# One unrolled stage for the input projection, the pooling mixer and the rest of the modulation, in place of two stages

## The chip, the cores and the metric

The kernel runs on one core of a Trainium2 chip. Its time is that of one execution on the device, in microseconds (us). PE is TensorE, ACT is ScalarE, DVE is VectorE, POOL is GpSimd, and SP is SyncE, whose queue issues nearly all DMAs here.

## The reference, cut to what matters

One layer of an encoder trunk is computed for 2048 rows of a new stream (the prompt) and for 16 new rows of each of 8 running streams, 2176 rows of 1024 in all.

```python
mod = silu(c) @ w_mod + b_mod                 # 6 groups of 1024 columns; w_mod is 1024 x 6144
h = rms_norm(x) * (1 + sc1) + sh1
proj = h @ w_in                               # u 256 | q 768 | k 768 | v 768 | f_logit 12
q, k = rms_norm(q) * q_gain, rms_norm(k) * k_gain      # per head of 64
logf = log_sigmoid(f_logit + b_f);  F = cumsum(logf)   # with the cached logf for the streams
pool_y = (window_sum(u, w) / count - u) @ w_pool       # four groups of 64 channels, windows 2, 4, 8, 16
att = forgetting_attention(q, k, v, F)
x = x + g1 * (concat(pool_y, att) @ w_out);  x = x + g2 * relu(rms_norm(x)*... @ w_up)**2 @ w_down
```

## The kernel before

Five stages run one after the other, with a barrier of all engines between: `modulation` (the first 2048 columns of mod), `projection`, `pooling`, `prompt_attention`, and `out_and_channel`. The change concerns `projection` and `pooling`.

In `projection` the rows are taken in blocks: block 0 has 5 tiles of 128 rows (four of the prompt, and the 8 streams as the fifth), blocks 1 to 3 have 4. Each tile is normalised (ACT, DVE), turned by PE into PSUM (`p_psx`, two buffers), and split into a high and a low part (`p_hT_hi` on ACT, `p_hT_lo` on DVE). The columns of `w_in` come in seven chunks, q q k k v v of 384 and `uf` of 268 (u and the 12 gate columns); a chunk's raw weights are split the same way (`p_whi` on ACT L453, `p_wlo` on DVE L525). A step is one chunk times one tile: 24 matmuls of PE (L632) into one of four PSUM banks (`p_psm`). PE may start step n when step n-4 has been taken from its bank. For q and k the taking is a chain that goes to and fro: ACT squares, DVE sums by head, ACT takes a root, DVE inverts and multiplies twice, ACT makes the high part of `p_split`, DVE the low part (L566, it signals `staged`), and SP stores. For v it is two copies of ACT and one subtraction of DVE. Each engine follows the same list of steps, `block_steps`, which puts the split of chunk c+1 behind the first step of chunk c. Blocks 1 and 2 are one loop body. u goes to DRAM by way of `p_nat`.

`pooling` loads u back, turns it with PE (L783), makes the window sums on DVE (L868 to L880) over all 2048 rows at once, multiplies them by `w_pool` (L810), turns the gates (L793) and sums them with a scan (L893), and multiplies the other 4096 columns of `w_mod` by silu(c): 16 pieces of 1 MB, three in flight (L93), 4 products of 512 columns each (L99).

Of the kernel before, what the change touches and what calls it, by code (L numbers as in the profile page):

```python
# [24 lines left out]
P = 128  # L25
D = 1024
# [176 lines left out]

HG = 6
QKV_W = HG * HD
UF_W = POOL + HEADS
CHUNKS = [("q", 0), ("q", 1), ("k", 0), ("k", 1), ("v", 0), ("v", 1), ("uf", 0)]
NCH = len(CHUNKS)
UF = NCH - 1


def tile_no(b, r):

    return tiles_before(b) + r


def tile_slot(b, r):
    return (r if isinstance(b, int) and b == 0 else TILES0 - TILES + r) % 2


def tile_half(b, r):

    return r // 2 if isinstance(b, int) and b == 0 else 2 * b + (1 + r) // 2


def step_taken(b, c, r):

    return not (isinstance(b, int) and b == 0 and c == 0 and r < 2)


def step_no(b, c, r):

    return NCH * tiles_before(b) + c * n_tiles(b) + r


def step_mod(b, c, r, n):

    first = 0 if isinstance(b, int) and b == 0 else NCH * (TILES0 - TILES)
    return (first + c * n_tiles(b) + r) % n


def step_half(b, c, r):

    if isinstance(b, int) and b == 0:
        return (c * TILES0 + r) // 2
    return b * (NCH * TILES // 2) + (NCH + c * TILES + r) // 2


def block_steps(b, following):


    R = n_tiles(b)
    for c in range(NCH):
        for r in range(R):
            yield "project", b, c, r
            if c == 0 and r == 0 and not (isinstance(b, int) and b == 0):
                yield "transpose", b, 0, TILES - 1
                yield "transposed", b, 0, TILES - 1
            if r == 0 and c + 1 < NCH:
                yield "weights", b, c + 1, 0  # L260
            if c == UF - 1 and following is not None:
                if r < 2:
                    yield "normalize", following, 0, r
                if r == 3:
                    yield "transpose", following, 0, 0
                    yield "transpose", following, 0, 1
                    yield "weights", following, 0, 0
            if c == UF and following is not None:
                if r < 2:
                    yield "transposed", following, 0, r  # L270
                    yield "normalize", following, 0, r + 2
                elif r == 3:
                    yield "transpose", following, 0, 2
                    yield "transposed", following, 0, 2


def projection(nc, t, sems):

    with ExitStack() as ctx:
# [3 lines left out]

        hT_hi = sb("p_hT_hi", [P, KT, TILES0 * P], F32R)
        hT_lo = sb("p_hT_lo", [P, KT, TILES0 * P], F32R)
        widths = [QKV_W, QKV_W, UF_W]
        raw = [sb(f"p_raw{i}", [P, KT, w]) for i, w in enumerate(widths)]
        w_hi = [sb(f"p_whi{i}", [P, KT, w], F32R) for i, w in enumerate(widths)]
        w_lo = [sb(f"p_wlo{i}", [P, KT, w], F32R) for i, w in enumerate(widths)]
        mod1 = sb("p_mod", [P, 2, 2 * D])  # L290
        shift1, scale1 = mod1[:, :, 0:D], mod1[:, :, D:2 * D]
# [6 lines left out]
        CONSTS = 1 + STREAMS + 3  # L298
# [7 lines left out]
        ps_x = [ctx.enter_context(nc.psum_tensor(f"p_psx{i}", [P, KT, P], F32)) for i in range(2)]  # L306
        ps_m = [ctx.enter_context(nc.psum_tensor(f"p_psm{i}", [P, 512], F32)) for i in range(4)]

        consts_in, ident0, ident_ready = sems("p_consts_in"), sems("p_ident0"), sems("p_ident_ready")
        consts_ready = sems("p_consts_ready")  # L310
        x_in = [sems(f"p_x_in{i}") for i in range(2)]
        squared, rms_ready, rstd_ready = sems("p_squared"), sems("p_rms_ready"), sems("p_rstd_ready")
        scaled, h_ready, hT_psum = sems("p_scaled"), sems("p_h_ready"), sems("p_hT_psum")
        hT_hi_ready, hT_ready = sems("p_hT_hi_ready"), sems("p_hT_ready")
        raw_in = [sems(f"p_raw_in{i}") for i in range(3)]
        w_hi_ready, w_ready, projected = sems("p_w_hi_ready"), sems("p_w_ready"), sems("p_projected")
        sq_ready, ss_ready, rmsh_ready, rh_ready = sems("p_sq_ready"), sems("p_ss_ready"), sems("p_rmsh_ready"), sems("p_rh_ready")
# [12 lines left out]
        def slot_taken(b, c):  # L330

            return not (isinstance(b, int) and b == 0 and (c < 2 or c == UF))

        def chunk_before(b, c):

            if 2 <= c < UF:
                return b * NCH + c - 2
            return b * NCH - (NCH - UF if c == UF else NCH - 4 - c)

        def steps_before(b, c):  # L340

# [10 lines left out]
        def _(sp):  # L352
            def load_x(b, r):
                s = tile_slot(b, r)
                if x_tile_taken(b, r):
                    sp.wait_ge(scaled, tile_no(b, r) - 1)
                if is_streams(b, r):
                    src = t["x_sample"].rearrange("b n d -> (b n) d")
                else:
                    src = t["x_prompt"][0, bass.ds(prompt_row(b, r), P), :]  # L360
                sp.dma_start(x[:, s, :], src).then_inc(x_in[s], 16)

            def load_weights(b, c):
                s = w_slot(c)
                if slot_taken(b, c):
                    sp.wait_ge(w_ready, chunk_before(b, c) + 1)
                kind, half = CHUNKS[c]
                w = t["w_in"][0].rearrange("(k p) n -> p k n", p=P)
                if kind == "uf":
                    sp.dma_start(raw[s][:, :, 0:POOL], w[:, :, 0:POOL]).then_inc(raw_in[s], 16)  # L370
                    sp.dma_start(raw[s][:, :, POOL:UF_W], w[:, :, IN_COLS - HEADS:IN_COLS]).then_inc(raw_in[s], 16)
                else:
                    col = POOL + "qkv".index(kind) * ATT + half * QKV_W
                    sp.dma_start(raw[s][:], w[:, :, col:col + QKV_W]).then_inc(raw_in[s], 16)

            def store(b, c, r):
                s = step_mod(b, c, r, 2)
                kind, half = CHUNKS[c]
                streams = is_streams(b, r)
                rows = slice(SEQ, ROWS) if streams else bass.ds(prompt_row(b, r), P)  # L380
                sp.wait_ge(staged, step_no(b, c, r) + 1)
                if kind == "uf":
                    for part in (slice(0, POOL // 2), slice(POOL // 2, POOL)):
                        sp.dma_start(t["u"][rows, part], nat[:, s, part]).then_inc(stored[s], 16)
                    return
                heads, cols = slice(half * HG, (half + 1) * HG), slice(half * QKV_W, (half + 1) * QKV_W)
                dst = t[kind + "_split"][rows, heads, :].bitcast(F32)
# [5 lines left out]
                sp.dma_start(dst, nat[:, s, :]).then_inc(stored[s], 16)  # L393

            load_x(0, 0)
            load_weights(0, 0)
            sp.dma_start(mod1[:, 0, :], t["mod"][0:1, 0:2 * D].broadcast_to([P, 2 * D])).then_inc(consts_in, 16)
            for s in range(STREAMS):
                sp.dma_start(mod1[NEW * s:NEW * (s + 1), 1, :],
                             t["mod"][1 + s:2 + s, 0:2 * D].broadcast_to([NEW, 2 * D])).then_inc(consts_in, 16)  # L400
            sp.dma_start(gain["q"][:], t["q_gain"].broadcast_to([P, HD])).then_inc(consts_in, 16)
# [1937 lines left out]
```

## Time and profile before

| | us |
|---|---|
| median of 3 runs (lowest, highest) | 3377.51 (3370.28, 3378.66) |
| the profiled execution: its time | 3375.69 |
| its span, first to last instruction | 3374.0 |
| PE, DVE, ACT busy | 3109.2, 2141.6, 1558.0 |
| first matmul of the projection | 67.61 |
| `pooling`, first DMA to the next stage's first DMA | 603.37 to 691.04 |

The span is the time from the first to the last instruction. A busy PE need not be at its peak, since matmuls overlap; its pace is read from the starts of successive matmuls, and the granted clock (PEclk, 1.00 is 2.4 GHz and 0.50 is 1.2 GHz) says at which clock.

### The profile page before, as it was taken

What the parts mean: (1) busy time and instruction counts of PE and PEld (TensorE: products, weight loads), DVE (VectorE), ACT (ScalarE), POOL (GpSimd) and SP (SyncE); (2) the same over time, 40 slices, a digit from 0 to 9 for tenths busy, and PEclk for the clock granted to TensorE, in tenths of its full rate; (3) what the DMA queues carried; (4) which work ended last, traced back from release to release, by engine and by line L of the source; (5) the groups of instructions that cost most, each with busy time, mean ns of one, the idle gap of its engine ahead of it and who ended that gap; (6) DMA issues with size and microseconds to landing.
All of it is one profiled execution on the core that took longest, in us unless ns stands there. A gap on an engine that the chain in (4) does not pass through costs nothing.

```text
span 3374.0 us, 47264 instructions
## 1 busy us (share of the span) xinstructions
PE 3109.2 (92%) x17260; PEld 2658.7 (79%) x17260; DVE 2141.6 (63%) x3295; ACT 1558.0 (46%) x2570; POOL 334.8 (10%) x276
## 2 busy tenths in 40 slices
PE   4999999559999999968999999999999999999998
PEld 2999999138878778846777777877888888888997
DVE  3656665628878778955555664566655675577554
ACT  2344443048878778823333433333334444334442
POOL 0000000101111111230002010020100210021001
PEclk7999999669999999988999999999999999999999
DMA  5566565754432433062434444444455645444332
GB/s 196 194 220 238 195 228 202 242 160 109 105 103 76 117 83 97 12 222 95 134 130 161 151 160 135 135 153 161 154 173 177 214 152 189 157 163 162 129 125 94
DMA packets 330672, 514.96 MB, mean 153 GB/s; under 512 B 24832, under 2 KB 266248, under 8 KB 323913
## 3 DMA queue, kind: packets, MB, share of 16 engines
q1 hardware_dynamic: 320157, 476.23, 43.5%
q0 software_dynamic: 10304, 36.06, 3.0%
q8 instruction: 115, 1.88, 0.2%
q14 instruction: 96, 0.79, 0.1%
HBM read 409.65 MB, written 90.13 MB: 148 GB/s over the span
## 4 chain that ended last, share of the span: by engine, by line
PE 47%; DVE 3%; issue 2%; DMA 2%; ACT 2%; POOL 1%; SPq 0%; DVEq 0%; POOLq 0%; ACTq 0%
PE c_psd L2170 22%; PE c_psu L2158 21%; PE c_pst L2214 1%; PE c_pst L2237 1%; DVE c_acc L2018 1%; DMA c_dn<-in_w_down_dram 1%; PE c_pst L2219 1%; ACT c_dn_hi L1881 1%; PE c_pst L2248 0%; DVE c_dn_lo L1976 0%; DMA c_dn<-in_w_out_dram 0%; SPq L1699 0%; POOL c_x L1787 0%; POOL c_x L1784 0%; DVE c_up_lo L1970 0%
## 5 line engine op out<-in xcount | busy, mean ns | idle before, releaser
L2158 PE MATMUL c_psu<-c_hT,c_up_hi 128*128 128x384 f32 (+1 forms) x2560 | 713.4, 359 | 3.5 <-DVE c_hT L2045 2.5
L2158 PEld LDWEIGHTS c_psu<-c_hT,c_up_hi 128*128 128x128 f32 x2560 | 467.6, 188 | 53.7 <-issue 13.0
L2170 PE MATMUL c_psd<-c_dn_hi,c_a_hi 128*128 128x512 f32 x1328 | 421.5, 399 | 42.6 <-DVE c_a_lo L1981 17.6
L2158 PE MATMUL c_psu<-c_hT,c_up_lo 128*128 128x384 f32 (+1 forms) x1280 | 457.4, 357 | 0.0
L2018 DVE TENSOR_TENSOR c_acc<-c_psd,c_acc 128x1024 f32<-128x1024 f32 x255 | 310.2, 1221 | 160.6 <-PE c_psd L2170 160.4
L2170 PE MATMUL c_psd<-c_dn_lo,c_a_hi 128*128 128x512 f32 x1328 | 411.4, 391 | 0.0
L2170 PE MATMUL c_psd<-c_dn_hi,c_a_lo 128*128 128x512 f32 x1328 | 410.7, 390 | 0.0
L1976 DVE TENSOR_TENSOR c_dn_lo<-c_dn,c_dn_hi 128x2048 fp32r<-128x2048 f32 x98 | 231.8, 2365 | 171.4 <-ACT c_dn_hi L1881 171.3
L632 PE MATMUL p_psm<-p_whi,p_hT_hi 128*128 128x384 f32 (+1 forms) x952 | 322.8, 339 | 17.5 <-DVE p_wlo L525 10.3
L2170 PEld LDWEIGHTS c_psd<-c_dn_hi,c_a_hi 128*128 128x128 f32 x1328 | 242.4, 189 | 104.3 <-issue 25.6
L632 PE MATMUL p_psm<-p_whi,p_hT_lo 128*128 128x384 f32 (+1 forms) x952 | 317.0, 333 | 0.0
L632 PE MATMUL p_psm<-p_wlo,p_hT_hi 128*128 128x384 f32 (+1 forms) x952 | 312.9, 329 | 0.0
L1285 DVE TENSOR_TENSOR a_pTl<-a_pst,a_pTh 128x512 fp32r<-128x512 f32 x480 | 288.3, 601 | 30.4 <-issue 17.7
L1988 DVE TENSOR_TENSOR c_a_lo<-c_relu,c_a_hi 128x384 fp32r<-128x384 f32 (+1 forms) x160 | 110.0, 690 | 291.4 <-ACT c_a_hi L1901 291.4
L2170 PEld LDWEIGHTS c_psd<-c_dn_lo,c_a_hi 128*128 128x128 f32 x1328 | 250.1, 188 | 53.9
L2170 PEld LDWEIGHTS c_psd<-c_dn_hi,c_a_lo 128*128 128x128 f32 x1328 | 249.9, 188 | 53.6
L1224 ACT ACTIVATE a_pTh<-a_pst 128x512 fp32r<-128x512 f32 x480 | 249.8, 529 | 66.9 <-PE a_pst L1369 54.8
L1369 PE MATMUL a_pst<-a_ident,a_probs 128*128 128x128 f32 x1632 | 264.8, 278 | 15.2 <-DVE a_pTl L1285 14.4
L1881 ACT ACTIVATE c_dn_hi<-c_dn 128x2048 fp32r<-128x2048 f32 x98 | 187.1, 1909 | 187.6 <-DMA c_dn<-in_w_out_dram 117.6
L1216 ACT ACTIVATE a_probs<-a_probs,a_nmax 128x1024 f32<-128x1024 f32 (+7 forms) x288 | 258.3, 897 | 14.5 <-DVE a_nmax L1276 14.5
L2158 PEld LDWEIGHTS c_psu<-c_hT,c_up_lo 128*128 128x128 f32 x1280 | 240.8, 188 | 20.7
L1896 ACT ACTIVATE c_relu<-c_psu 128x384 f32<-128x384 f32 (+1 forms) x160 | 84.6, 529 | 368.0 <-PE c_psu L2158 368.0
(239 smaller groups left out, 5183.0 us busy)
## 6 DMA issues: line engine op xcount, KB each, us to landing
c_up<-in_w_up_dram SPq DMA_DIRECT2D x80, 1024.0 KB, 7.4
c_dn<-in_w_down_dram SPq DMA_DIRECT2D x80, 1024.0 KB, 5.0
p_raw<-in_w_in_dram SPq DMA_DIRECT2D x24, 1536.0 KB, 7.5
s_kv<-in_cache_k_dram SPq DMA_DIRECT2D x16, 1536.0 KB, 8.5
s_kv<-in_cache_v_dram SPq DMA_DIRECT2D x16, 1536.0 KB
c_dn<-in_w_out_dram SPq DMA_DIRECT2D x18, 1024.0 KB, 5.0
o_wm<-in_w_mod_dram SPq DMA_DIRECT2D x16, 1024.0 KB, 7.1
q_split<-p_split SPq DMA_DIRECT2D x34, 384.0 KB, 2.3
```

The source lines that it names most:

```text
L632: last = pe.matmul(bank[:, 0:w], a[:, k, rows], wt[s][:, k, :], start=(k == 0 and i == 0), stop=(k == KT - 1 and i == 2))
L1216: act.activation(p, p, ACT.Exp, scale=-1.0, bias=nmax[:, i, c:c + 1], accum_out=total[:, i, piece:piece + 1]).then_inc(S["exped"], 1)
L1224: act.activation(pT_hi[idx % 4][:, a:], ps_t[turn_bank(idx)][:, a:], ACT.Copy).then_inc(S["hi_ready"], 1)
L1285: dve.tensor_tensor(pT_lo[idx % 4][:, a:], ps_t[turn_bank(idx)][:, a:], pT_hi[idx % 4][:, a:].bitcast(F32), ALU.subtract).then_inc(S["lo_r ...
L1369: last = pe.transpose(ps_t[turn_bank(idx)][:, P * q:P * q + P], probs[b][:, q, P * kt:P * kt + P], ident[:])
L1881: act.activation(high, raw, ACT.Copy).then_inc(dn_hi_ready, 1)
L1896: act.activation(r[:, g, 0:w], ps_u[g][:, 0:w], ACT.Relu).then_inc(relu_done, 1)
L1976: dve.tensor_tensor(low, raw, high.bitcast(F32), ALU.subtract).then_inc(dn_ready, 1)
L1988: dve.tensor_tensor(a_lo[u % 2][:, g, 0:w], r[:, g, 0:w], a_hi[u % 2][:, g, 0:w].bitcast(F32), ALU.subtract).then_inc(a_ready, 1)
L2018: dve.tensor_tensor(to, bank, to, ALU.add).then_inc(tile_taken, 1)
L2158: last = pe.matmul(ps_u[g][:, 0:w], weights[j % 2][:, k, f], x[:, k, 0:w], start=(k == 0 and n == 0), stop=(k == KT - 1 and n == 2))
L2170: last = pe.matmul(ps_d[n % 2][:, half, :], a[u % 2][:, g, cols], weights[:, g, 512 * half:512 * (half + 1)], start=(g == 0 and j == 0), s ...
```

## The change

The two stages become one, `front`, without loops. Three lists made at build time set the order on every engine: `front_steps` (the steps), `side_work` (what follows a step on all engines) and `AUX` (the side work that shares one PSUM bank, `o_psa`, in turn).

- The chunk order is q0, u, q1, k0, k1, v0, v1. The gate columns ride with q0 (396 columns). u is computed turned (its weights stand in PE, up to 512 rows stream through), so that it needs no transposes and no trip through DRAM.
- The split of chunk c+1 stands behind step (c, 1), and there is one raw buffer where there were three. `p_psx` has one buffer where it had two, and in block 0 the transposes of tile r+1 follow step r.
- Window sums, the product with `w_pool` (`mix`), gate sums (`gate`, `lf`), and one piece of w_mod (`mod`) each follow one step. The pieces of w_mod go through one buffer (`wm`, the memory of `p_smod`), loaded by SP behind the step's store.
- Prompt rows of `q_nat` are not stored, since only those of the streams are read.

```diff
-CHUNKS = [("q", 0), ("q", 1), ("k", 0), ("k", 1), ("v", 0), ("v", 1), ("uf", 0)]
+CHUNKS = [("q", 0), ("u", 0), ("q", 1), ("k", 0), ("k", 1), ("v", 0), ("v", 1)]
-            if r == 0 and c + 1 < NCH:
-                yield "weights", b, c + 1, 0
+        put(at(0, 1), "weights", b, U)
+        put(at(0, 3), "weights", b, 2)
+        for c in range(2, LAST):
+            put(at(c, 1), "weights", b, c + 1)
...
+            for r in range(TILES):
+                put(at(LAST, r + R - TILES), "turn", b + 1, r)
+                put(at(LAST, r + R - TILES), "turned", b + 1, r)
...
+        first = chunk_end(b, U)
+        put(first, "gate", b, 0)
+        put(first + 1, "window", b, 0)
+        put(first + 2, "mix", b, 0)
+        put(first + 3, "lf", b, 0)
+        put(first + 4, "window", b, 1)
+        put(first + 6, "mix", b, 1)
+        if b == 0:
+            put(first + 5, "hist", 0, 0)
+            put(first + 7, "window_s", 0, 0)
+            put(first + 8, "mix_s", 0, 0)
...
+            n = first + (13 if b == 0 else 8) + 2 * i
+            put(n, "mod", j // KT, j % KT)
...
+            def load_mod(j):
+                if j == 0:
+                    sp.wait_ge(S["h_ready"], TILES0)
+                else:
+                    sp.wait_ge(O["wm_used"], j)
+                load_mod_weights(sp, t, wm[:], REST_GROUPS[j // KT], j % KT, O["wm_in"])
...
+                pe.wait_ge(S["h_ready"], n + 1)
+                if n:
+                    pe.wait_ge(S["hT_ready"], n)
...
+                elif what == "gate":
+                    act.activation(fa[:, tiles, :], fa[:, tiles, :], ACT.Exp, scale=-1.0).then_inc(O["f_exp"], 1)
+                    act.activation(fa[:, tiles, :], fa[:, tiles, :], ACT.Ln, bias=1.0).then_inc(O["f_log"], 1)
...
-    for stage in (modulation, projection, pooling, prompt_attention, out_and_channel):
+    for stage in (modulation, front, prompt_attention, out_and_channel):
```

The first place is SP's queue. Before, the pieces of w_mod stand in a row of their own in `pooling`:

```order
L87 DMA o_bm<-in_b_mod_dram 9x2x512 x4
L93 DMA o_wm<-in_w_mod_dram 128x2048 x3
L93 DMA o_wm<-in_w_mod_dram 128x2048 [waits m_w_in0] x13
L730 DMA mixT<-o_y 128x1024 [waits p_ss_ready]
L730 DMA mixT<-o_y 128x1152 [waits p_ss_ready]
```

After it, this stands in SP's queue at the steps (k1, 1) to (v0, 0) of block 1 (semaphores that are used again are printed under an older name: `m_chained` stands for `p_scaled` here):

```order
L471 DMA k_split<-p_split 128x768 [waits p_staged]
L477 DMA out_dram<-p_nat 128x384
L449 DMA p_raw<-in_w_in_dram 128x8x384 [waits p_w_ready]
L434 DMA p_x<-in_x_prompt_dram 128x1024 [waits m_chained] x2
L93 DMA p_smod<-in_w_mod_dram 128x2048 [waits o_wm_used]
L533 DMA mod<-o_mo 9x512 [waits o_mod_ready]
```

The load of a piece of w_mod now stands behind a store that waits for `staged`, and here also behind a weight load that waits for the split (`w_ready`).

The second place is DVE around the split of a k or q chunk. Before, in chunk k0 of block 0, the split of the next weights (L525) stands between the chains of two steps:

```order
L564 TENSOR_TENSOR p_nat<-p_square,p_kgain 128x384 [waits p_stored0,p_normed]
L566 TENSOR_TENSOR p_split<-p_nat,p_split 128x6x64 [waits p_hi_ready]
L525 TENSOR_TENSOR p_wlo<-p_raw,p_whi 128x3072 [waits p_w_hi_ready]
L553 TENSOR_REDUCE p_ssh<-p_square 128x6 [waits p_sq_ready]
L555 RECIPROCAL p_rh<-p_rh 128x6 [waits p_rmsh_ready]
```

After it, this stands from the end of step (q1, 0) of block 1 to the split for k0 (L747 to L761 are the chain of a step, L777 and L782 the window sums, L697 the split):

```order
L761 TENSOR_TENSOR p_split<-p_nat,p_split 128x6x64 [waits p_hi_ready]
L777 TENSOR_TENSOR o_sums<-o_z 128x526 [waits p_staged,o_aux_made]
L782 SCALAR_TENSOR_TENSOR o_mixed<-o_sums,o_z 64x512 [waits o_chain]
L777 TENSOR_TENSOR o_sums<-o_sums 128x524 [waits o_chain]
L782 SCALAR_TENSOR_TENSOR o_mixed<-o_sums,o_z 64x512 [waits o_chain]
L747 TENSOR_REDUCE p_ssh<-p_square 128x6 [waits p_sq_ready]
L751 RECIPROCAL p_rh<-p_rh 128x6 [waits p_rmsh_ready]
L753 TENSOR_TENSOR p_square<-p_psm,p_rh 128x384 [waits p_rh_ready]
L759 TENSOR_TENSOR p_nat<-p_square,p_qgain 128x384 [waits p_stored1,p_normed]
L761 TENSOR_TENSOR p_split<-p_nat,p_split 128x6x64 [waits p_hi_ready]
L697 TENSOR_TENSOR p_wlo<-p_raw,p_whi 128x8x384 [waits p_w_hi_ready]
```

Window sums now stand between the chains, and the split stands behind the second step of a chunk instead of the first.

The third place is PE behind step (v1, 2) of block 0, where a transpose of the next block and a piece of w_mod stand between two steps:

```order
L932 MATMUL p_psm<-p_whi,p_hT_lo 128x384
L906 MATMUL p_psx<-p_ident,p_h 128x128 [waits m_mod_ready,m_cT_psum]
L906 MATMUL p_psx<-p_ident,p_h 128x128 x7
L99 MATMUL o_psw<-p_smod,o_cT 9x512 [waits o_wm_in]
L99 MATMUL o_psw<-p_smod,o_cT 9x512 x3
L932 MATMUL p_psm<-p_whi,p_hT_hi 128x384 [waits p_staged]
```

The piece of w_mod came out of a stage of its own to this place; the row behind it is the next step, which PE reaches when the piece has landed and been multiplied.

## Rows read from the trace of the kernel before

**Rows 1.** Windows: us, busy by engine (instructions), granted clock, DMA share, GB/s

```profile
67.60:225.70 158.10, 150.61 (x890) 149.07 (x890) 100.38 (x149) 66.86 (x117) 0.00 (x0) 0.97 0.57 198
225.70:350.60 124.90, 118.77 (x706) 117.56 (x705) 77.55 (x113) 53.66 (x91) 0.00 (x0) 0.99 0.64 221
...
473.60:593.00 119.40, 116.10 (x682) 115.21 (x680) 66.63 (x105) 45.21 (x78) 0.00 (x0) 0.99 0.53 188
593.00:691.00 98.00, 46.35 (x208) 15.28 (x208) 52.10 (x66) 9.68 (x15) 14.94 (x36) 0.67 0.77 237
```

**Rows 2.** Waits, 67 to 593 us: us in total, times, longest

```profile
PE p_psm L632 <- DVE p_wlo L525: 10.3, 6, 2.0
PE p_psm L632 <- DVE p_split L566: 7.1, 4, 4.4
```

**Rows 3.** Timeline of PE in block 0: start, us, line, operation [idle before]

```profile
98.44 0.66 PE L632 MATMUL p_psm<-p_whi,p_hT_hi 128*128 128x384 f32 x1 [4.36 <-DVE p_split L566]
98.89 0.52 PE L632 MATMUL p_psm<-p_wlo,p_hT_hi 128*128 128x384 f32 x1
...
102.09 0.52 PE L632 MATMUL p_psm<-p_whi,p_hT_lo 128*128 128x384 f32 x1
...
103.51 0.34 PE L632 MATMUL p_psm<-p_wlo,p_hT_hi 128*128 128x384 f32 x1
...
109.31 0.33 PE L632 MATMUL p_psm<-p_wlo,p_hT_hi 128*128 128x384 f32 x1
```

**Rows 4.** Timeline of DVE over one q chunk of block 2

```profile
378.63 0.56 DVE L566 TENSOR_TENSOR p_split<-p_nat,p_split 128x384 fp32r<-128x384 f32 x1 [0.59 <-ACT p_split L483]
381.29 3.36 DVE L525 TENSOR_TENSOR p_wlo<-p_raw,p_whi 128x3072 fp32r<-128x3072 f32 x1 [2.10 <-ACT p_whi L453]
384.56 0.55 DVE L553 TENSOR_REDUCE p_ssh<-p_square 128x6 f32<-128x384 f32 x1
...
388.02 0.55 DVE L553 TENSOR_REDUCE p_ssh<-p_square 128x6 f32<-128x384 f32 x1
...
397.70 0.56 DVE L566 TENSOR_TENSOR p_split<-p_nat,p_split 128x384 fp32r<-128x384 f32 x1 [0.59 <-ACT p_split L483]
```

**Rows 5.** Timeline of ACT behind the last projection step

```profile
593.37 1.28 ACT L516 ACT_TABLE_LOAD   x1
594.67 0.37 ACT L516 ACTIVATE p_fa<-p_fa 128x204 f32<-128x204 f32 x1
595.06 1.28 ACT L518 ACT_TABLE_LOAD   x1
```

**Rows 6.** Groups of instructions of DVE, 603 to 691 us: busy, mean ns

```profile
L868 DVE TENSOR_TENSOR o_sums<-o_sums 128x2060 f32<-128x2060 f32 (+2 forms) x4 | 9.2, 2300 | 0.1
L875 DVE SCALAR_TENSOR_TENSOR o_mixed<-o_sums,o_z 64x2033 f32<-64x2033 f32 x4 | 9.1, 2272 | 0.1
L893 DVE TENSOR_TENSOR_SCAN o_nf<-o_nl,o_zero 12x2048 f32<-12x2048 f32 x1 | 4.4, 4411 | 0.0
```

**Rows 7.** Groups of instructions, 41 to 603 us: busy, mean ns, idle before

```profile
L542 DVE TENSOR_TENSOR p_hT_lo<-p_psx,p_hT_hi 128x1024 fp32r<-128x1024 f32 x17 | 20.7, 1219 | 9.7 <-ACT p_hT_hi L470 9.7
...
L470 ACT ACTIVATE p_hT_hi<-p_psx 128x1024 fp32r<-128x1024 f32 x17 | 17.4, 1022 | 15.9 <-PE p_psx L617 13.1 <-PE p_psm L632 2.6
```

**Rows 8.** The tile `m_w`, 1 MB pieces of w_mod in the first stage

```profile
DMA to landing us min/median/max: 4.7/6.8/8.8
```

**Rows 9.** The tile `p_raw`, raw weights of a chunk (1.5 MB)

```profile
DMA to landing us min/median/max: 5.8/6.8/16.1
```

**Rows 10.** Timeline of PE in `pooling`

```profile
633.85 1.05 PE L99 MATMUL o_ps<-o_wm,o_cT 128*9 128x512 f32 x8 [0.97 <-DMA o_wm<-in_w_mod_dram]
...
677.36 4.27 PE L810 MATMUL o_ps<-o_mixed,o_w 128*128 128x512 f32 x10 [0.46 <-ACT o_y L820]
```

**Rows 11.** Timeline of SP, end of `pooling`

```profile
683.76 5.14 SPq L738 DMA_DIRECT2D mod<-o_mo  x8
691.04 0.41 SPq L1107 DMA_DIRECT2D a_rows_q<-q_split  x1
```

More of the change, by code:

```diff
@@ L277, in projection, with chunk_no, u_pieces, front_steps @@
-def projection(nc, t, sems):
+def chunk_no(b, c):
+    return NCH * b + c
+def u_pieces(b):
+    w = n_tiles(b) * P
+    return [(0, w)] if w <= 512 else [(0, w // 2), (w // 2, w)]
+def front_steps():
+    for b in range(BLOCKS):
+        for c, (kind, half) in enumerate(CHUNKS):
+            if kind == "u":
+                for h in range(2):
+                    for piece in range(len(u_pieces(b))):
+                        yield "cols", b, h, piece
+            else:
+                for r in range(n_tiles(b)):
+                    yield "rows", b, c, r
@@ L279, in projection, with front @@
+SIDE = side_work()
+AUX = [what for n in sorted(SIDE) for what in SIDE[n] if what[0] in ("mix", "lf", "hist", "mix_s", "lc", "u_out")]
+AUX_NO = {what: n for n, what in enumerate(AUX)}
+def front(nc, t, sems):
     with ExitStack() as ctx:
@@ L349, in projection, with dmas, stores_before, events @@
+        def dmas(step):
+            _, b, c, r = step
+            return 1 if CHUNKS[c][0] == "q" and not is_streams(b, r) else 2
+        def stores_before(m):
+            return 16 * sum(dmas(ROW_STEPS[i]) for i in range(m % 2, m, 2))
+        def events(eng_step, eng_side):
+            for n, step in enumerate(STEPS_F):
+                eng_step(n, *step)
+                for what in SIDE.get(n, ()):
+                    eng_side(*what)
         block = ctx.enter_context(nc.Block())
@@ L376, in store @@
[L376 to L377 removed]
+                if kind == "u":
+                    if b:
+                        sp.wait_ge(S["projected"], products_through(b - 1, U))
+                    sp.dma_start(u_raw[:], w_cols[:, :, 0:POOL]).then_inc(S["u_in"], 16)
+                    return
+                if b or c:
+                    before = chunk_no(b, c) - (2 if c == 2 else 1)
+                    sp.wait_ge(S["w_ready"], before + 1)
+                col = POOL + "qkv".index(kind) * ATT + half * QKV_W
@@ L378, in store, with step @@
+            def step(n, what, b, c, r):
+                if what == "cols":
+                    return
+                m = ROW_NO[what, b, c, r]
+                s = m % 2
                 kind, half = CHUNKS[c]
                 streams = is_streams(b, r)
[L380 to L385, printed above, removed]
+                rows = slice(SEQ, ROWS) if streams else slice(prompt_row(b, r), prompt_row(b, r) + P)
@@ new lines, in _ @@
+            sp.dma_start(hist[:], t["cache_pool"][0].rearrange("b n c -> (b n) c")).then_inc(O["hist_in"], 16)
+            sp.wait_ge(O["w_zeroed"], 1)
+            for g in range(len(WINDOWS)):
+                part = slice(GD * (g % 2), GD * (g % 2) + GD)
+                sp.dma_start(pool_w[part, g // 2, part], t["w_pool"][0, g]).then_inc(O["w_in"], 16)
+            sp.dma_start(pscale[:], t["pool_scale"][0].rearrange("(a p) -> p a", p=P),
+                         allow_slow_non_contiguous=True).then_inc(O["w_in"], 16)
@@ L473, in project, with step @@
+            def transposed(b, r):
+                act.wait_ge(S["hT_psum"], tile_no(b, r) + 1)
+                if b:
+                    act.wait_ge(S["projected"], STEP_AT["rows", b - 1, LAST, r] + 1)
+                act.activation(hT_hi[:, :, r * P:(r + 1) * P], ps_x[:], ACT.Copy).then_inc(S["hT_hi_ready"], 1)
+            def step(n, what, b, c, r):
+                if what == "cols":
+                    return
                 kind, half = CHUNKS[c]
-                s = step_mod(b, c, r, 2)
@@ L631, in project @@
                     for i, (a, wt) in enumerate(((hT_hi, w_hi), (hT_hi, w_lo), (hT_lo, w_hi))):
-                        last = pe.matmul(bank[:, 0:w], a[:, k, rows], wt[s][:, k, :],
+                        last = pe.matmul(bank[:, 0:w], a[:, k, rows], wt[s][:, k, 0:w],
                                          start=(k == 0 and i == 0), stop=(k == KT - 1 and i == 2))
-                last.then_inc(projected, 1)
-            pe.wait_ge(ident_ready, 1)
-            for r in range(2):
-                transpose(0, r)
@@ L908 @@
+            pe.wait_ge(S["ident_ready"], 1)
+            transpose(0, 0)
+            for n, step_n in enumerate(STEPS_F):
+                step(n, *step_n)
+                if n + 1 < TILES0:
+                    transpose(0, n + 1)
+                for what in SIDE.get(n, ()):
+                    side(*what)
 QB = 4
```

999 lines of the change are left out of this document (510 added, 489 removed).

## The prediction

> **What bounds the kernel now.** I read the windows first, then PE's waits, then the queues of the engines that PE waits for. The two stages to be merged lie between 67.6 us, the first matmul, and 691.0, where the next stage issues its first load [rows 1, 11]. In the windows of the blocks the reader is to see that PE is nearly always busy and its clock at 0.97 to 0.99: the projection runs at PE's pace. The last window, 98.0 us of `pooling` with the barriers around it, has PE busy for 46.35 only, at a mean clock of 0.67. That is what a merged stage could hide. In the waits, PE lost 10.3 us to splits of weights and 7.1 to full banks, little in 525 us [rows 2].
>
> The second thing to see is how near ACT and DVE come to being the bound. At full clock matmuls start 0.1758 us apart (103.51 to 109.31 is 33 of them), so a step of 24 takes 4.22 us and a chunk of four 16.9 [rows 3]. On DVE a q chunk goes from 378.63 + 0.56 to 397.70 + 0.56: 19.07 us for four chains of 3.4 each (from one L553 to the next: 384.56 to 388.02) and one split, which adds 5.5 [rows 4]. So in q and k chunks the chain is slower than PE. Before, that is paid from a lead: PE runs up to four banks ahead in those chunks, and v and uf give the lead back.
>
> **What the change removes.** The 98 us behind the last projection step go (593.0 to 691.0). What comes back is the tail of the last v step: two copies of ACT and a subtraction, two stores to be issued and landed, the barrier. At the end of `pooling` the next stage began 2.1 us after the last store was issued (683.76 + 5.14 to 691.04) [rows 11]; with some 3 for the taking and the issues I take 5 for the tail. Net: -93.
>
> **Work of PE's own that moves in.** 16 pieces of w_mod at 1.05 at full clock: 17 [rows 10]. Eight products with `w_pool`: five products, one of them short, took 4.27, so 1.0 each: 8 [rows 10]. Some 30 small transposes: 3, an estimate at a tenth of a us each. For u nothing: before, 17 tiles stream 24 x 268 columns; after, u streams 24 x 2 x 2176 and the gates 17 x 24 x 12, which is the same 109,344. Sum: +28. If nothing else happened, the change would win 65 us.
>
> **What PE now has to wait for.** The side work is written into each engine's stream, and PE can't pass it. I followed block 1 through its waits with the durations of the rows; t is us from its first step. A chain that starts afresh takes 4.1, behind another 3.4.
> - q0 keeps PE's pace, chains end at 8.4, 12.8, then the split of u (two thirds of [rows 4]) to 16.5, chains to 19.9 and 23.3, the split for q1 to 28.9. PE does u from 17.3 to 28.5 and starts q1 at 28.9.
> - DVE copies u (1.5), then the gate: ACT loads a table for Exp and one for Ln, 1.28 each [rows 5], and DVE stands until Ln is done: 34.4. The next root needs its table back (1.28): (q1, 0) ends at 39.5, not 38.2. The window sums, 2.30 for 2060 columns, so 0.66 for 527 [rows 6]: four to 42.2. PE has ended (q1, 1) at 37.6 and stands at `mix`: **4.6**.
> - Chain (q1, 1) to 45.6, split for k0 to 51.1, chain, gate sums 2.6 (a quarter of L893, and two small operations), chain, six window sums to 64.5. PE's `lf` waits for the bank that ACT empties behind the split: **0.5**. The second `mix` waits for 64.5: **2**. Chains (k0, 0), (k0, 1) and the split end at 76.8; PE is at k1 at 75: **1.9**.
> - w_mod. SP issues piece j+1 behind the store of the step of piece j, so after that step's chain, and behind (c, 1) also after the split and the loads that stand there. Alone, 1 MB lands in 4.7 us [rows 8]; behind 1.5 MB of weights [rows 9] and two tiles of x I take 9. PE comes back for it after two steps, 8.4 us. Counted from the end of a piece on PE: from (k0, 3) DVE ends the chain 8.7 later, the issues take 1, the landing 4.8; PE is back after 10.3 (k1's wait included): 4.2, **5** with a product at the lower clock. From (k1, 1): the chain is done, split 5, issues 1.4, landing 9.4, against 9.0: **6.8**. From (k1, 3) it lands in time. From (v0, 1): split 6, issues 1.3, landing 8, against 8.4: **6.8**. From (v0, 3) in time.
> - Turning block 2: one `p_psx`, and DVE has the split, one normalisation and the low parts in line: **2.3**.
>
> These are 29.9 us, the first and the two long w_mod waits followed by a lower clock. After the wait of 4.36 us PE's matmuls started 0.32 us apart (98.89 to 102.09 is ten), 0.145 slower than at full clock, for some 14 of them: 2.0 us [rows 3]. I add 7 for these: **37** for block 1. Block 2 has four pieces of w_mod and so no wait at (v0, 3), but a longer one at the turn: **29**. Block 3 has neither w_mod nor turns, but its `u_out` waits for the bank that ACT empties behind the split of k1 (6): **16**.
>
> Block 0 is the worst: **74**. Its tiles are turned one by one: each of four waits for ACT's high part (1.02) and DVE's low part (1.22) [rows 7] with 0.2 of hand-over, 9.8, and the short waits leave the clock low for part of it. The chains start only after the fifth tile is turned, as before, but that is then 15 us later: 15. u's four short steps then meet chains that are behind (9). The first `mix` stands behind gate, table and the counts (8), the second behind `hist` and six window sums (8), `mix_s` behind split and twelve stream sums (12), two pieces of w_mod (10 and 9), the turns (3).
>
> Sum of waits after: 74 + 37 + 29 + 16 = 156. Before: 67.6 to 593.0 is 525, and PE's own work is 17 x 6 x 4.22 + 17 x 24 x 0.123 + 15 transposes of 0.8 = 492 (0.123 and 0.8 are estimates from the pace of [rows 3], 268 against 384 columns and eight matmuls of 128): 33. So +123.
>
> **The sum.** 3375.7 - 93 + 28 + 123 = 3434 us for an execution like the profiled one, which lies 1.8 below the median of the runs, within their spread of 8.4. I predict 3434, 1.7% slower.
>
> **The unknown costs.** A piece of w_mod lands in 4.7 at best and in 8.8 at worst in its own stage [rows 8]; with 4.7 everywhere the four long waits shrink by 4 each and both neighbours stay: -16, with 8.8 for the lone ones too +20. The clock falls after 1.8 to 2 us of waiting in some cases and not in others; none of it would be -28, all +10. The gate, in four blocks, is 3 loads of 1.28. Of these the Trainium skill (ScalarE: Activation LUTs, "What ACT_TABLE_LOAD costs" and "Table sets: the hidden batching unit") says otherwise: a switch costs about 2.66 us with a drain, one set holds both exp and ln, and calls should be batched by set. By that page a gate has one switch and one back, 5.3 instead of 3.85, and the sum would be 3440. Here Exp and Ln took a load each, and the activation began within 0.02 us of the load's end [rows 5], so the rows decide. The walk itself, 30 waits, each out by a us either way in common direction: 30.
>
> **Rivals.**
> 1. *The waits stay as small as before, and TensorE is the bound* (faster). Place: `mix` and `w_ready` on PE in q1 to k1. It happens if DVE's side work fits in the gaps that its chain leaves; in the windows DVE is busy for 77.55 of 124.9 us, so 47 are free [rows 1], and a block's side work is some 15. Against it: the gaps are hand-overs of 0.4 to 2.1 us to ACT inside a chain [rows 4], and side work stands between chains, so it adds to them. With 33 us of waits: 3375.7 - 93 + 28 = 3311. It decides at 95 us of waits: below that the change is faster. Chance 0.13.
> 2. *w_mod is always there in time.* If SP is not held up behind `staged` and the splits, seven waits, 54 us, go: 3380, no change. For it: the queue moved 237 GB/s in `pooling` [rows 1], so 1 MB is no load on it. Against: the order of SP's queue. Chance 0.12.
> 3. *The clock stays low between waits* (slower still). The granted clock in `pooling`, where PE waited again and again, was 0.67 on average. If q1 to k1 of each block ran at 0.85, some 60 us a block, 30 us more: 3465. Chance 0.07.
>
> **Numbers.** My forecast, 3400 to 3460, has 0.68. The range for 8 in 10 is 3365 to 3468: it takes in rival 2 and most of rival 3 and leaves out rival 1. Three runs of this kernel spread by 0.25%, so I take 0.3%, 10 us, as no change. Faster: rival 1 and the better end of rival 2, 0.16. Same: the rest of rival 2, 0.09. Slower: 0.75.
>
> **What would show it.** Right: the new stage's first matmul at 67 to 70, block 1's first step near 300 (before 225.7), block 2's near 460, the next stage's first load near 750; PE's waits led by DVE's window sums at `mix` and by the DMA of `p_smod`, each 15 us or more in total, 40 to 60 for the latter; granted clock in the stage near 0.9; the chain of a q step still 3.4. Wrong: if the next stage starts before 691, I have counted waits that the banks absorb; if waits for `p_smod` are under 20, I have SP's queue wrong; if block 1 starts before 280, the start of block 0.

## The result, and the profile after

The changed kernel takes 3442.07 us (median of four runs, 3441.85 to 3447.67), beside 3375.82 for the kernel before: a ratio of 1.0202, with a 95% interval of 1.0185 to 1.0220. It is 2% slower; 3434 was predicted.

The windows of the four blocks, as in [rows 1]:

```profile
71.30:314.70 243.40, 183.29 (x953) 168.18 (x953) 123.46 (x202) 72.62 (x122) 0.00 (x0) 0.86 0.49 163
314.70:480.50 165.80, 137.80 (x714) 123.77 (x712) 94.17 (x139) 59.56 (x95) 0.00 (x0) 0.90 0.54 191
480.50:636.20 155.70, 132.90 (x698) 121.26 (x697) 94.03 (x139) 59.52 (x95) 0.00 (x0) 0.91 0.54 191
636.20:760.00 123.80, 112.08 (x597) 106.71 (x596) 73.32 (x118) 47.59 (x76) 0.00 (x0) 0.97 0.42 149
```

Against 158.1 and 124.9 us for the first two blocks of before, PE's idle share has grown, and its granted clock has gone from 0.97 to 0.99 down to 0.86 to 0.91 wherever it waits often. What PE waits for in the merged stage, as in [rows 2] (the 31.0 for `p_h` is the wait for the first normalised tile, ahead of the first product):

```profile
PE o_psw L99 <- DMA p_smod<-in_w_mod_dram: 51.3, 7, 11.5
PE p_psx L906 <- DVE p_h L709: 31.0, 1, 31.0
PE o_psa L954 <- DVE o_mixed L782: 17.1, 6, 3.4
PE p_psm L932 <- DVE p_hT_lo L714: 9.6, 4, 2.5
PE p_psx L906 <- DVE p_hT_lo L714: 9.1, 4, 3.3
PE o_psa L958 <- DVE o_mixeds L809: 9.0, 1, 9.0
PE p_psm L932 <- DVE p_split L761: 5.7, 1, 5.7
...
PE o_psa L954 <- DVE o_zs L848: 5.2, 1, 5.2
PE p_psm L920 <- DVE p_split L761: 4.6, 1, 4.6
PE o_psa L980 <- ACT o_y L659: 4.1, 1, 4.1
PE p_psm L932 <- DVE p_wlo L697: 3.3, 3, 1.9
```

One such wait in full. PE's timeline: the first products of the stage, a piece of w_mod, the next one after an idle time of 11.50, and block 1's first product:

```profile
71.28 0.67 PE L932 MATMUL p_psm<-p_whi,p_hT_hi 128*128 128x396 f32 x1 [2.46 <-DVE p_hT_lo L714]
71.75 0.53 PE L932 MATMUL p_psm<-p_wlo,p_hT_hi 128*128 128x396 f32 x1
72.08 0.53 PE L932 MATMUL p_psm<-p_whi,p_hT_lo 128*128 128x396 f32 x1
...
224.25 1.05 PE L99 MATMUL o_psw<-p_smod,o_cT 128*9 128x512 f32 x8
...
245.39 1.89 PE L99 MATMUL o_psw<-p_smod,o_cT 128*9 128x512 f32 x8 [11.50 <-DMA p_smod<-in_w_mod_dram]
...
314.69 0.42 PE L932 MATMUL p_psm<-p_whi,p_hT_hi 128*128 128x396 f32 x1
```

SP's timeline beside it, and the next stage's first load:

```profile
224.69 0.43 SPq L477 DMA_DIRECT2D out_dram<-p_nat  x1
229.62 0.39 SPq L449 DMA_DIRECT2D p_raw<-in_w_in_dram  x1
...
235.39 0.34 SPq L471 DMA_DIRECT2D k_split<-p_split  x1
...
236.32 0.87 SPq L93 DMA_DIRECT2D p_smod<-in_w_mod_dram  x1
...
772.89 0.39 SPq L1190 DMA_DIRECT2D a_rows_q<-q_split  x1
```

The piece's buffer was free at 225.30 (224.25 + 1.05). SP asked for the next at 236.32, 11.0 us later, behind a load of weights that waits for VectorE's split and a store that waits for its last subtraction. It landed 9.0 us after that.

The bookkeeping. From the first projection product to the end of the last, the front took 525.3 us before (67.61 to 592.93) and takes 695.9 (71.28 to 767.16): +170.6. PE's waits in it went from 21.0 to 124.8, its busy time from 504.2 to 573.3. The windows of the front, before and after:

```profile
67.61:592.93 525.32, 504.24 (x2977) 499.67 (x2976) 322.32 (x478) 219.49 (x374) 0.00 (x0) 0.98 0.59 207
71.28:767.16 695.88, 573.25 (x2994) 526.78 (x2994) 385.83 (x599) 240.17 (x387) 0.00 (x0) 0.90 0.50 174
```

The 98.1 us of `pooling` and its barriers are gone, 5.7 come back as a tail, the start is 3.7 later, and the stages behind are 15.8 shorter (2667.2 against 2683.0): 170.6 - 98.1 + 5.7 + 3.7 - 15.8 = +66.1, which is the difference of the spans, 3440.1 and 3374.0.

### The profile page after: what moved, and what is told of

Its sections match the earlier page's. It is cut to its first block, busy times and chain, and to the rows that moved or that the text cites. A ratio compares the mean times of both kernels' runs of the same rounds, so it can differ in the third digit from the quotient of the medians.

```text
span 3440.1 us, 46302 instructions
## 1 busy us (share of the span) xinstructions
PE 3122.6 (91%) x17062; PEld 2661.8 (77%) x17062; DVE 2151.9 (63%) x3351; ACT 1569.5 (46%) x2571; POOL 321.0 (9%) x258
## 4 chain that ended last, share of the span: by engine, by line
PE 46%; DVE 3%; issue 2%; DMA 2%; ACT 1%; POOL 1%; SPq 0%; DVEq 0%; POOLq 0%; ACTq 0%
PE c_psd L2253 22%; PE c_psu L2241 21%; PE c_pst L2297 1%; PE c_pst L2320 1%; DVE c_acc L2101 1%; PE c_pst L2302 1%; DMA c_dn<-in_w_down_dram 1%; ACT c_dn_hi L1964 1%; DMA c_dn<-in_w_out_dram 0%; PE c_pst L2331 0%; DVE c_dn_lo L2059 0%; POOL c_x L1870 0%; SPq L1782 0%; POOL c_x L1867 0%; DVE c_up_lo L2053 0%
## 5 line engine op out<-in xcount | busy, mean ns | idle before, releaser
L2241 PEld LDWEIGHTS c_psu<-c_hT,c_up_hi 128*128 128x128 f32 x2560 | 467.3, 188 | 53.8 <-issue 13.2
L932 PE MATMUL p_psm<-p_whi,p_hT_hi 128*128 128x384 f32 (+1 forms) x816 | 298.7, 366 | 18.7 <-DVE p_hT_lo L714 9.6
L932 PE MATMUL p_psm<-p_wlo,p_hT_hi 128*128 128x384 f32 (+1 forms) x816 | 287.1, 352 | 0.0
L932 PE MATMUL p_psm<-p_whi,p_hT_lo 128*128 128x384 f32 (+1 forms) x816 | 287.0, 352 | 0.0
```

What stands on the lines that cost most here:

```text
L932: last = pe.matmul(bank[:, 0:w], a[:, k, rows], wt[s][:, k, 0:w], start=(k == 0 and i == 0), stop=(k == KT - 1 and i == 2))
L2241: last = pe.matmul(ps_u[g][:, 0:w], weights[j % 2][:, k, f], x[:, k, 0:w], start=(k == 0 and n == 0), stop=(k == KT - 1 and n == 2))
```

## The experiments

The theory: PE's work is the smaller part; it waits because side work stands late in the queues of SP and VectorE. Rivals: transfers contend, VectorE and ScalarE are themselves too slow, or ScalarE's tables are dearer than their rows. All kernels are the changed one with an edit. "Front", waits and clock are of the profiled execution, first to last projection product, as above. An interval of 0.2% either way is some 6 us, and the kernel before, run anew beside each group of kernels, took 3375.0 to 3378.5: a difference of that size between two rows is not shown by their times alone.

| kernel | us | ratio to before, 95% | front | PE's waits | clock |
|---|---|---|---|---|---|
| changed kernel | 3442.1 | 1.0202 (1.0185 to 1.0220) | 695.9 | 124.8 | 0.90 |
| pieces, SP ahead of stores | 3410.7 | 1.0097 (1.0079 to 1.0116) | 662.9 | 103.3 | 0.93 |
| pieces, by POOL | 3408.9 | 1.0089 (1.0067 to 1.0111) | 660.3 | 99.3 | 0.93 |
| no w_mod product | 3390.8 | 1.0048 (1.0029 to 1.0068) | 642.0 | 98.2 | 0.92 |
| products later | 3435.7 | 1.0171 (1.0153 to 1.0188) | 685.3 | 119.6 | 0.91 |
| turns ahead | 3434.1 | 1.0164 (1.0145 to 1.0183) | 683.9 | 115.1 | 0.91 |
| high halves first | 3431.1 | 1.0152 (1.0132 to 1.0172) | 682.7 | 116.4 | 0.91 |
| windows on POOL | 3428.8 | 1.0150 (1.0131 to 1.0169) | 677.6 | 114.9 | 0.91 |
| four edits | 3372.6 | 0.9986 (0.9976 to 0.9996) | 618.1 | 65.7 | 0.94 |
| four edits, windows on POOL | 3353.9 | 0.9925 (0.9912 to 0.9939) | 602.1 | 58.0 | 0.96 |
| the same, POOL's requests, gate's end later | 3366.5 | 0.9961 (0.9947 to 0.9974) | 611.5 | 60.7 | 0.95 |
| gate's end later | 3451.4 | 1.0214 (1.0198 to 1.0230) | 702.2 | 129.6 | 0.90 |
| 32 more table switches | 3490.0 | 1.0324 (1.0308 to 1.0339) | 740.5 | 169.3 | 0.88 |

**Who asks for the pieces.** SP with the request ahead of the step's stores:

```diff
 for n, step_n in enumerate(STEPS_F):
+    for what in SIDE.get(n, ()):
+        if what[0] == "mod": side(*what)
     step(n, *step_n)
```

> The changed kernel, with the request for the next w_mod piece moved on SP from behind the stores of the step to ahead of them; all else stays. Theory (the pieces are late because SP asks late, behind a store that waits for the last subtraction of its step): a request now goes out when the piece before has been used, two steps of 4.2 to 4.4 us ahead of its use, and a landing takes 4.7 to 8.8, so the 51.3 us for which PE waited for p_smod fall under 10, the steps at the lower clock behind them (an estimate of 2 us each for 7) go too, and the time falls from 3442 to 3375 to 3395. Rival (the 16 DMA engines are busy at half and the pieces collide with weights and stores, so that an earlier request lands later): landings grow past 10 us, over 30 us of waits stay and the time stays above 3420.

POOL in SP's place, `load_mod_weights(pool, ...)` in a loop behind its constants:

> The changed kernel, with the requests for the w_mod pieces issued by POOL, which has no other work in this stage, instead of SP. Theory (late requests): as with the requests ahead of the stores on SP, waits for p_smod under 10 us and 3375 to 3395, the same within 10. Rival 1 (contention on the DMA engines): waits over 30 stay, time above 3420. Rival 2 (a POOL request takes longer on its way): waits of 1 to 3 us at each of 15 pieces, 3395 to 3420, with the SP variant faster by 15 or more.

And no product at all, with the bias alone in `t.mod`:

> The changed kernel without the rest of the w_mod product: no pieces are loaded or multiplied, t.mod gets the bias (plus one) alone. It prices all of that part. Theory (late requests, 17 us of own PE work and the lower clock behind the waits): 51 + 17 + 10 to 16 less, 3358 to 3368. Rival (the 16 MB of pieces slow the other transfers and with them other waits): more than 95 less, under 3347. Second rival (the time in which PE waits for the pieces is used by VectorE to catch up, and the waits move to its windows and subtractions): less than 60 off, above 3382.

With POOL's requests the late pieces are gone, and the landings are not longer (6.0 us median, before the edit 7.0): contention falls as the reason. Yet the front is only 35.6 shorter, and both kernels miss the theory's 3375 to 3395. POOL's time lies in its second rival's range, but the waits of 1 to 3 us at each piece did not come. PE's waits with POOL's requests:

```profile
PE p_psx L901 <- DVE p_hT_lo L709: 17.1, 5, 9.8
PE p_psm L927 <- DVE p_wlo L692: 12.6, 6, 5.8
...
PE o_psw L99 <- DVE o_mo L878: 6.2, 1, 6.2
...
PE o_psw L99 <- DMA p_smod<-in_w_mod_dram: 1.0, 1, 1.0
```

All waits together fell by 25.5 only (124.8 to 99.3): of the 50.3 us saved at the pieces 24.8 came back, as waits for turned tiles (9.1 before), split weights (3.3) and `mod_out`. The reading is that VectorE, while PE stood at a piece, caught up with what PE needs next. SP ahead of its stores leaves 25.4 us, 11.2 of them in one wait: the request went out at 234.19, behind the weights' load at 230.19 and two loads of x. Without the product the time is 51 less, not 74 to 84: the second rival there, waits that move, is the one that holds.

**The pooling's products later** (`mix` 4 and 9 steps behind `u`, not 2 and 6; `mix_s` 13, not 8):

> The changed kernel with the products of the pooling placed later behind the steps: the window of a half is followed by its product 3 steps later (before 1 and 2), the window of the sample rows by its product 3 steps later (before 1), the transposes of u 12 to 16 steps behind u (before 7 to 11). Theory (the window sums stand behind the staging of a step in VectorE's queue, about 10 us late, and only the place of the product is too early): the 17.1 + 5.4 + 9.0 us of waits for o_mixed and o_mixeds and 4.1 for o_y fall under 8 in all, some 8 us of lower clock go too, and the time falls by 25 to 40 to 3402 to 3417. Rival (VectorE is itself too slow in these chunks): the waits move to p_split at L932 and to the w_mod pieces, which follow closely in block 0, and the time falls by less than 12.

The waits for `o_mixed` and `o_mixeds` went, and 18.4 us for `p_wlo` (3.3 in the changed kernel), 10.9 for `o_y` (4.1) and 4.8 for `o_ys` came. 6 us were won: the rival's size, but not its place, since the waits for `p_split` stayed as they were and those for the pieces fell from 51.3 to 49.8.

**Turns ahead of the step** in the prologue (`transpose(0, n + 1)` put before `step(n, ...)`):

> The changed kernel, with the prologue's five turns put ahead of the step instead of behind it: PE turns row tile r + 1 before it multiplies row tile r. Theory (a step waits for the turned tile that it uses since the turn stands directly ahead of it, 2.4 us and then a step at the lower clock): ScalarE's copy and VectorE's subtraction of a tile now lie under the step of the tile before, the four waits at L932 for p_hT_lo (9.6 us) and 5 to 7 us of lower clock go, and the time falls by 8 to 17, to 3425 to 3434. Rival (the normalizing of the tiles on VectorE sets the pace of the prologue): the waits move to p_h at the turns and the time stays within 6 of 3442.

The four waits of 2.4 are gone, the front is 12.0 shorter, the time 8.0: as the theory said, at the edge of its range. PE's one buffer `p_psx`, where there were two, is a rival that no run tried: PE's waits for it to come free are 9.1 us in the changed kernel, 17.1 with POOL's requests. The one raw buffer cost no such wait; in the front ScalarE never stood for the landing of `p_raw`.

**ScalarE's half of a split one step earlier** (a `"high"` event at (c, 0) for ScalarE, `"weights"` at (c, 1) for VectorE as it was):

> The changed kernel, with ScalarE's half of each weight split one step ahead of VectorE's half (now both stand behind the same step, and VectorE stands idle for 60.6 us in all ahead of its 24 subtractions of weights, 2.5 each, for ScalarE's copies of 2.77). Theory (what comes late is what stands behind VectorE's own waiting in its one queue): the idle time ahead of p_wlo falls under 20 us, everything behind it comes earlier, and the time falls by 10 to 25, to 3417 to 3432. Rival (ScalarE's copy then stands ahead of the squares of the step, so that VectorE waits there instead, or it waits for the weights' landing): idle time ahead of p_ssh or p_nat grows by what is saved and the time stays within 8 of 3442.

11 us faster, inside the theory's range. VectorE's idle time ahead of `p_wlo` fell from 46.8 to none in the stage, but 37 of it now stands ahead of `p_ssh` (32.0 to 69.4): of the idle time, the theory for a fifth and the rival for the rest.

**The four edits together:**

> Four edits in one: w_mod pieces asked for by POOL, turns of the prologue ahead of the step, the pooling's products three steps behind their windows, ScalarE's half of the weight splits a step earlier. Theory (each wait is a matter of where a piece of work stands in a queue; together they leave the slack that one alone passes on to the next): waits of PE in the stage fall from 125 us to under 40, most stretches at the lower clock go, the next stage starts at 670 to 695 instead of 773 and the time is 3340 to 3375. Rival (VectorE and ScalarE, handing each q and k step back and forth, are slower than PE's 4.3 us a step, so that freed time turns up as other waits, as with the pieces, where 51 us of waits were worth 33): the next stage starts at 705 to 730 and the time is 3380 to 3405.

They shorten the front by 77.8; alone they gave 35.6 + 10.6 + 12.0 + 13.2 = 71.4. They add up, and a little more. The time is inside the theory's range, just; the next stage's start, 696.7, lies between the two, and 65.7 us of waits are left where the theory had under 40.

**The windows on POOL**, alone and with the others:

```diff
-        dve.scalar_tensor_tensor(mixed, dst, 1.0 / (2 * by), z, ALU.mult, ALU.subtract)
+        link(pool.tensor_scalar(mixed, dst, 1.0 / (2 * by), None, ALU.mult))
+        pool.tensor_tensor(mixed, mixed, z, ALU.subtract)
```

> The changed kernel, with the pooling's window sums (about 31 us of VectorE's time) on POOL, which has no other work here; its form multiplies and subtracts in two instructions where VectorE takes one. Theory (VectorE's queue is what is late): PE's waits for o_mixed go from 22 us to whatever POOL needs, between none, if its additions take under 2 us, and 45 if they take twice what VectorE takes and the chain of nine ends after its step; waits for p_hT_lo and p_wlo behind the windows shrink; time 3420 to 3440. Rival (POOL is far slower than VectorE at 128 x 512 in f32, or slows VectorE while it runs): waits for o_mixed over 45, time above 3450.

> The four edits together, with two differences: the pooling's window sums run on POOL, and so the w_mod pieces are asked for by SP ahead of the stores; the products stand 2 to 5 steps behind their windows, the transposes of the gate sums 2 steps behind a product, the ninth and later w_mod pieces one step later. Theory (all waits are work that stands late in VectorE's queue or behind it): the waits left with the four edits (o_y and o_ys 17 us, o_mo 7, p_wlo 12, p_hT_lo 19) fall by half, as VectorE has 31 us less to do, and SP's later requests cost 5 to 10 at the first pieces; next stage at 675 to 692, time 3350 to 3368, faster than the kernel before. Rival (what is left is the handing back and forth of each q and k step between VectorE and ScalarE, and POOL's sums slow VectorE): next stage above 700, time 3372 to 3390.

Alone 13 us faster, with the others the fastest kernel of the study, 0.75% under the kernel before. In that version SP asks for the pieces and some side work stands at other steps too, so the windows' own part in the 18.8 us under the four edits is not separated. POOL is slower at each instruction (1.13 us for an addition of 128 x 524, VectorE 0.71); alone, PE waited 17.2 us for it, 14.1 at one place, and with the others only once. The pieces cost 21.9, where 5 to 10 were expected. PE's waits in the front of that version:

```profile
PE o_psw L99 <- DMA p_smod<-in_w_mod_dram: 21.9, 6, 7.9
PE p_psm L969 <- DVE p_wlo L789: 14.2, 7, 3.6
PE p_psx L943 <- DVE p_hT_lo L806: 7.8, 4, 2.5
PE o_psa L1005 <- DVE o_nf L893: 5.8, 1, 5.8
...
PE o_psa L991 <- POOL o_mixed L630: 0.9, 1, 0.9
```

**The gate.** Eight more one-column activations behind each gate, Exp and Ln by turns:

> The changed kernel, with eight more activations of one column behind each of the four gates, by turns Exp and Ln, 32 more switches of ScalarE's table on top of the 12. Theory (the rows: 1.28 us a load, the activation starts at once): 32 x (1.28 + 0.2) = 47 us more of ScalarE's time, 11.9 behind each gate, all in front of a square that VectorE and then PE wait for; ScalarE has idle time in these chunks, so a half to the whole of it reaches PE: 3465 to 3490. Rival (a drain of 1.4 us more at each switch): 92 us of ScalarE's time, gaps of 1 us and more between a load and its neighbours, 3485 to 3530.

47.9 us slower, beside 32 x (1.28 + 0.20) = 47.4 by the rows and 92 by the rival. The time, 3490.0, lies in both ranges; what decides is ScalarE's timeline at one gate, which has nothing between load and activation. That the two agree to half a us is chance: in the front ScalarE was busy for 46.6 us more, and the front grew by 44.6.

```profile
358.33 1.28 ACT L658 ACT_TABLE_LOAD   x1
359.63 0.20 ACT L658 ACTIVATE p_tab<-p_eps 128x1 f32<-128x1 f32 x1
359.83 1.28 ACT L657 ACT_TABLE_LOAD   x1
```

Does VectorE's own wait for the gate carry this? Its last instruction behind the window (`put(first + 1, "gate_end", b, 0)`):

> The changed kernel, with the last instruction of the gate on VectorE, which waits for ScalarE's Exp and Ln with their two table loads, moved from ahead of the first window to behind it. Theory (VectorE stands idle at this place in its one queue, so the 32 added switches turned up whole in the time): the 7.5 us of idle time there go, the first window and its product come 2 to 4 us earlier in each block, and the time falls by 6 to 16, to 3426 to 3436. Rival (ScalarE's squares of the steps behind the gate are what comes late, wherever VectorE waits): the idle time moves to p_ssh and the time stays within 5 of 3442.

No. VectorE's timeline in block 1 of the changed kernel, and then of this one:

```profile
346.97 0.21 DVE L830 SCALAR_TENSOR_TENSOR p_fz<-p_fz,p_fa 128x48 f32<-128x48 f32 x1 [1.86 <-ACT p_fa L654]
348.53 0.55 DVE L747 TENSOR_REDUCE p_ssh<-p_square 128x6 f32<-128x384 f32 x1 [1.35 <-ACT p_square L630]
```

```profile
352.49 0.55 DVE L748 TENSOR_REDUCE p_ssh<-p_square 128x6 f32<-128x384 f32 x1 [3.43 <-ACT p_square L631]
```

The idle time of 1.86 joined that of the next line, whose square stands behind the same loads on ScalarE. The time is 9 us worse by the medians; 6.3 of that is front, where no single row grew by more than 1.6. The intervals of the two kernels overlap, so a loss is not shown, but neither is the gain of 6 to 16.

**The last version**, with both:

> The version with windows on POOL, with the w_mod pieces asked for by POOL behind its windows and the gate's last instruction two steps later. Theory (late requests and VectorE's place in its queue): the 21.9 us of waits for p_smod fall to under 3, of which half comes back as waits for p_wlo, o_mo and p_hT_lo; the gate is worth 4 to 8; time 3334 to 3346. Rival (what is left is paced by the weights' split on VectorE, so that freed waits come back whole): 3348 to 3356.

A miss: 12.6 slower than without the two. The 21.9 us for pieces went to 0.2, and 10.0 for `p_wlo`, 7.3 for turned tiles and 7.3 for `o_y` came. PE's waits together rose by 2.7 only (58.0 to 60.7), its busy time by 6.8 at a clock of 0.95 for 0.96. How much of it is the gate's end, which won nothing alone, was not separated.

## Why the prediction was right, and where it was off

- *The walk through block 1.* It held in its large terms: `mix` 3.45 and 2.71 (predicted 4.6 and 2), pieces of w_mod 4.27, 7.85 and 7.58 (4.2, 6.8, 6.8), the turn 2.12 (2.3); the waits of 0.5 and 1.9 for `lf` and for split weights did not come. The block took 165.8; start near 300 and next start near 460 had said 160. The chain of a q step is still 3.45 (355.49 to 358.94 on VectorE).
- *SP's queue, 40 to 60 us for `p_smod`.* 51.3 in seven waits. The two requests ahead of stores or by POOL show that the order of SP's queue is the cause.
- *Rival 2, pieces always in time, 54 us.* Its condition was made true, and it gave 33, not 54: the step of it that fails is that the other waits stay what they are.
- *Block 0, 74 us, the term most mis-sized.* As listed its terms add up to 83.8; the 74 comes out if the 9.8 for the turns is part of the 15. Read so, its waits were smaller than walked (turns and full banks at `u` 20.3 for 24; `mix_s` 9.0 for 12; 62.4 in all), but the block was 243.4 long, some 10 over. The missing part is the clock: at 0.86 PE was busy for 183.3 with 953 products, in the fastest version at 0.95 for 166.4 with 950. That is 17 us for the lower clock in one block, where the term had a few. Over the front it is 573.3 against 544.0, 29 us: a part of rival 3 came with the forecast.
- *Waits and clock in the sum.* By its own "none of it would be -28" the 156 us held 28 for the lower clock, so 128 for waits; the waits came to 124.8. PE's busy time grew by 69.0, of which the forecast put 28 down as own work (17 of that is shown: 563.2 busy with POOL's requests, 546.1 with no w_mod product). The other 41 are, on that reckoning, the lower clock: the clock is the term that was too small. Rival 1's break-even is off by a little, too: with 33 us of waits before and 65 to win it lies at 98 us, not 95.
- *The first product at 67 to 70:* 71.28, since VectorE stood until 63.76 for the last constant (before until 60.09).
- *The next stage near 750:* 772.9, 23 late. That the total is only 8 off is luck, no merit of the sum, which took the stages behind as unchanged: they were 15.8 shorter. The twelve kernels above with the same later code have 2670 to 2678 there, the changed one 2667, the one before 2683. PE waited 15.0 instead of 18.7 us for the first `a_rows_k`, and 3.5 instead of 10.2 for `a_out`. Why is open; no run tried it.
- *Gate and tables.* The rows decided rightly; the load of 1.28 is the page's too, the drain isn't seen. The Trainium skill (ScalarE: Activation LUTs, "What ACT_TABLE_LOAD costs") has 2.66 us for a switch with its drain; the 32 added switches would by that be about 85 us, an estimate, with 6 for the activations. They cost 47.9. The sum had counted the gate's time whole (its 3440 is four times 1.45 more), and so it came: of 46.6 us more on ScalarE 44.6 reached the front.

## What to carry to other kernels

Work put "behind a step" is as late as the queue it stands in, and each engine has one: before side work is merged into a stage that runs at PE's pace, follow the queue of each helper through one block (with row durations the walk through block 1 was right within 2 us a wait). A wait is worth less than it shows when the engine behind it uses that time to catch up: 51 us for the pieces were worth 33, while four edits in different queues together gave 69.5. Work may go to an engine that is slower at it, if nobody waits there. And the lower clock belongs in the sum behind every wait of some length, not behind a few.

## What the hardware did that was not expected

POOL slowed VectorE, though not every instruction. VectorE's timeline in the fastest version, and POOL's beside it:

```profile
297.03 0.56 DVE L845 TENSOR_TENSOR p_square<-p_psm,p_rh 128x384 f32<-128x384 f32 x1
297.62 0.56 DVE L851 TENSOR_TENSOR p_nat<-p_square,p_qgain 128x384 f32<-128x384 f32 x1
298.77 1.37 DVE L853 TENSOR_TENSOR p_split<-p_nat,p_split 128x384 fp32r<-128x384 f32 x1 [0.59 <-ACT p_split L726]
...
314.70 0.56 DVE L845 TENSOR_TENSOR p_square<-p_psm,p_rh 128x384 f32<-128x384 f32 x1
316.48 1.47 DVE L853 TENSOR_TENSOR p_split<-p_nat,p_split 128x384 fp32r<-128x384 f32 x1 [0.59 <-ACT p_split L726]
```

```profile
296.85 1.49 POOL L622 TENSOR_SCALAR o_mixed<-o_sums 64x512 f32<-64x512 f32 x1
298.43 1.30 POOL L624 TENSOR_TENSOR o_mixed<-o_mixed,o_z 64x512 f32<-64x512 f32 x1
...
316.44 1.09 POOL L624 TENSOR_TENSOR o_mixed<-o_mixed,o_z 64x512 f32<-64x512 f32 x1
```

The subtraction with both inputs in SBUF, 0.56 alone, ends 0.41 and 0.42 us after POOL's subtraction, which has two such inputs as well; the product that reads PSUM keeps its 0.56. So does the product `p_nat`, with both inputs in SBUF, beside POOL's multiplication with one: in nine such pairs `p_nat` took 0.56 to 0.60 and the multiplication 1.48 to 1.49, as it does alone. VectorE's busy time in the front is 363.9, with the four edits and its own windows 382.3: of the 32.4 us of window rows that went to POOL, 14.0 came back in this way. The Trainium skill (SBUF — State Buffer, "Who interferes with whom") says that a VectorE instruction with two SBUF inputs contends with a GpSimd instruction that reads SBUF, and one with a single SBUF input doesn't, outside certain modes. The rows agree for POOL's subtractions; for the nine multiplications, which read SBUF too, they show no contention.

TensorE's clock lost more than expected, and mostly behind the longer waits. PE's timeline in the changed kernel, behind a wait of 2.37 us and behind one of 5.72:

```profile
81.69 0.45 PE L932 MATMUL p_psm<-p_whi,p_hT_hi 128*128 128x396 f32 x1 [2.37 <-DVE p_hT_lo L714]
81.98 0.34 PE L932 MATMUL p_psm<-p_wlo,p_hT_hi 128*128 128x396 f32 x1
82.16 0.34 PE L932 MATMUL p_psm<-p_whi,p_hT_lo 128*128 128x396 f32 x1
...
110.17 0.70 PE L932 MATMUL p_psm<-p_whi,p_hT_hi 128*128 128x396 f32 x1 [5.72 <-DVE p_split L761]
110.66 0.53 PE L932 MATMUL p_psm<-p_wlo,p_hT_hi 128*128 128x396 f32 x1
110.99 0.53 PE L932 MATMUL p_psm<-p_whi,p_hT_lo 128*128 128x396 f32 x1
```

Products 0.33 us apart are at the lower of its two levels, 1.2 GHz, those 0.18 apart at 2.4 GHz. Of the four prologue waits of 2.4 us the first, which follows 31.0 us of idle time and a turn, had such products behind it (71.75 to 72.08), the third some ten, from 90.80 on, the second and the fourth none; each of the 13 waits of 4 us and more in the front had some. The granted clock over block 0 was 0.86.
